# Order of work at the layer seams: weight halves, last squares, the sum and the root

## The edit

At a seam ScalarE casts the next layer's first piece ahead of input tiles 6 and 7, and GpSimd subtracts its low half ahead of the addition of square 5. Squares 6 and 7 move into the next layer, behind the second piece's cast, and their additions behind the second piece's low half. The first two outputs of a layer are made one after the other, where two layers made them together; the sum comes in the middle of the second output, and in `linear` the root always comes behind the cast of the third piece, with ScalarE's loop there unrolled.

```diff
--- before.py
+++ after.py
@@ -361,6 +361,14 @@
         pool.tensor_tensor(c.r[:], self.sq[:, 0, :] if k == 1 else c.r[:], self.sq[:, k % 4, :], ALU.add
                            ).then_inc(c.squares_added.sem, 1)
 
+    def last_squares(self, act):
+        for k in range(DT - 2, DT):
+            self.square(act, k)
+
+    def last_added(self, pool):
+        for k in range(DT - 2, DT):
+            self.add(pool, k)
+
     def ready(self, pe, k):
         pe.wait_ge(self.c.input_low.sem, self.c.input_low.at(k + 1))
 
@@ -584,7 +592,7 @@
     pairs, odd = nb // 2, nb % 2
     total = nb * np_
     (loads, halved), c.started = c.started, (len(then), 1) if then else (0, 0)
-    takes_second, fresh_root = halved < 2, not beside
+    takes_second = halved < 2
     if normal and normal.width or takes:
         halved = 2
     scaled, turned = scaled or takes, True
@@ -654,13 +662,11 @@
                     act.wait_ge(squares_added.sem, squares_added.at(max(i - 4, 1)))
                 act.activation(sq[:, i % 4, :], dst[:, i, :], ACT.Square).then_inc(c.squared.sem, 1)
 
-            def made_input(i, last=False):
+            def made_input(i):
                 act.wait_ge(c.bank_free.sem, c.bank_free.at(3 + i))
                 makes.high(act, i)
-                if i:
+                if 0 < i < nb - 1:
                     makes.square(act, i - 1)
-                if last:
-                    makes.square(act, i)
 
             def high_then(s):
                 nw = then[s].shape[1]
@@ -672,8 +678,7 @@
                 normal.scalar(act)
             if takes and takes_second:
                 split_second(c, act, wd, 2)
-            if takes and fresh_root:
-                takes.root(act)
+                takes.last_squares(act)
             if root_of or makes:
                 act.preload_act_table_set(LOG_AND_EXP)
             for k in range(kt if src else 0):
@@ -684,26 +689,28 @@
 
                 act.wait_ge(c.piece_free.sem, c.piece_free.at(1) + m)
                 act.copy(half(c.w_hi, s), raw(s)).then_inc(c.hi_done.sem, 1)
-                if takes and beside and m == 2:
+                if takes and m == 2:
                     takes.root(act)
                 if beside:
                     beside[1](act, m)
                 if root_of and q == np_ - 1 and i >= 2:
                     square(i - 2)
                 if makes and q == np_ - 1 and i:
+                    if i == nb - 1 and then:
+                        high_then(0)
                     for k in range(0 if i == max(1, halved // np_) else i - 1, i):
                         made_input(k)
             if beside:
                 for m in range(halved):
                     beside[1](act, m)
-            pieces(one, None if beside or root_of or makes else act.Fori, halved)
+            pieces(one, None if beside or root_of or makes or takes else act.Fori, halved)
             for m in range(nb, nb + 2 if beside else nb):
                 beside[1](act, m)
             if root_of:
                 square(nb - 2)
             if makes:
-                made_input(nb - 1, last=True)
-            if then:
+                made_input(nb - 1)
+            elif then:
                 high_then(0)
             if beside:
                 beside[1](act, nb + 2)
@@ -737,6 +744,7 @@
                 normal.gpsimd(pool)
             if takes and takes_second:
                 low_second(c, pool, wd)
+                takes.last_added(pool)
             for m in range(halved if more and more[2] else 0):
                 more[2](pool, m)
             pieces(one, None if root_of or makes or more and more[2] else pool.Fori, halved)
@@ -754,8 +762,8 @@
                 if tail:
                     pool.sem_inc(c.lo_done.sem, 2)
                 low_then(0)
-            for k in range(nb - 3, nb) if makes else ():
-                makes.add(pool, k)
+            if makes:
+                makes.add(pool, nb - 3)
 
         @block.tensor
         def _(pe):
@@ -775,14 +783,14 @@
                         normal.ready(pe, k)
                     elif first and takes:
                         takes.ready(pe, k)
+                    elif second and k == pt // 2:
+                        takes.sum(pe)
                     elif first:
 
                         pe.wait_ge(c.dve_done.sem, c.dve_done.at(k + 1))
                     mm = passes(pe, c.ps[:, bank0 + r, :], half(c.w_hi, s)[:, at], half(c.w_lo, s)[:, at],
                                 hi(q * pt + k), lo(q * pt + k), q == 0 and k == 0, q == np_ - 1 and k == pt - 1)
                 mm.then_inc(c.piece_free.sem, 1)
-                if takes and first:
-                    takes.sum(pe)
                 if takes and turned and second:
                     takes.turn(pe)
                 if more:
@@ -2187,6 +2195,7 @@
                         act.wait_ge(c.c_ready.sem, c.c_ready.at(1) + i)
                         act.activation(gate[:, r, :], gate[:, r, :], ACT.Silu).then_inc(c.act_done.sem, 1)
                     split_second(c, act, D, 4)
+                    x_in.last_squares(act)
                     high(1, 1)
                     x_in.root(act)
                     act.preload_act_table(ACT.Silu)
@@ -2213,6 +2222,7 @@
                             pool.tensor_tensor(c.w_lo[:, at], c.ring[:, u * SLOT:u * SLOT + D], c.w_hi[:, at].bitcast(F32),
                                                ALU.subtract).then_inc(c.lo_done.sem, 1)
                     low_second(c, pool, D)
+                    x_in.last_added(pool)
                     low(0, 2)
                     low(0, 3)
                     with pool.Fori(1, pairs) as p:
@@ -2242,14 +2252,14 @@
                     pe.wait_ge(c.lo_done.sem, c.lo_done.at(3))
                     for k in range(DT):
                         x_in.ready(pe, k)
-                        if k == 5:
+                        mm = tile(0, k)
+                    mm.then_inc(c.piece_free.sem, 1)
+                    pe.wait_ge(c.lo_done.sem, c.lo_done.at(4))
+                    for k in range(DT):
+                        if k == DT // 2:
                             x_in.sum(pe)
-                        for m in range(2):
-                            if k == 0 and m == 1:
-                                pe.wait_ge(c.lo_done.sem, c.lo_done.at(4))
-                            mm = tile(m, k)
-                            if k == DT - 1:
-                                mm.then_inc(c.piece_free.sem, 1)
+                        mm = tile(1, k)
+                    mm.then_inc(c.piece_free.sem, 1)
                     piece(0, 2)
                     piece(0, 3)
                     with pe.Fori(1, pairs) as p:
@@ -2528,15 +2539,15 @@
 
                 def first_latents():
                     pe.wait_ge(c.lo_done.sem, split_at(0))
-                    for k in range(DT):
-                        x_in.ready(pe, k)
-                        if k == 5:
-                            x_in.sum(pe)
-                        for x in range(2):
+                    for x in range(2):
+                        for k in range(DT):
+                            if x == 0:
+                                x_in.ready(pe, k)
+                            elif k == DT // 2:
+                                x_in.sum(pe)
                             at = slice(x * D + k * P, x * D + (k + 1) * P)
                             mm = passes(pe, c.ps[:, x, :], c.w_hi[:, at], c.w_lo[:, at], hh(k), hl(k), k == 0, k == DT - 1)
-                            if k == DT - 1:
-                                mm.then_inc(made.sem, 1)
+                        mm.then_inc(made.sem, 1)
 
                 first_latents()
                 pe.wait_ge(mats_loaded.sem, mats_loaded.at(16))
```

## The computation

```python
def rms_norm(x, w):
    xf = x.astype(jnp.float32)
    y = xf * lax.rsqrt(jnp.mean(xf * xf, axis=-1, keepdims=True) + NORM_EPS)
    return (y * w.astype(jnp.float32)).astype(x.dtype)

def swiglu(h, w_gate, w_up, w_down):
    return (jax.nn.silu(h @ w_gate) * (h @ w_up)) @ w_down

    for i in range(DEPTH):
...
            h = rms_norm(x, mix_norm_even[j])
            x = x + ssd_gla_layer(h, ...)
...
        x = x + swiglu(rms_norm(x, ffn_norm[i]), w_gate[i], w_up[i], w_down[i])
```

## Where the time went without the edit

| | |
|---|---|
| time, median of 3 runs | 3734.86 us (3732.55 to 3738.3) |
| profiled execution | 3736.19 us, span 3734.2 us |
| TensorE busy | 3568.3 us, 96% of the span |
| GpSimd, ScalarE busy | 1662.3 us (45%), 1388.6 us (37%) |
| TensorE's wait at line 544 for the low half of line 750 | 26.7 us in 4 places |
| mean granted TensorE clock | 0.985 |

### Profiler output for the unedited kernel

One profiled execution on the slowest core, in us unless ns is written; L12 is line 12 of the kernel. 1 busy time (PEld: TensorE's weight loads), 2 busy tenths in 40 slices (PEclk: granted clock), 3 DMA queues, 4 the chain that ended last, 5 costly groups with the idle time before them and its releaser, 6 DMA issues. The chain is left out here.

```text
span 3734.2 us, 50019 instructions
## 1 busy us (share of the span) xinstructions
PE 3568.3 (96%) x17323; PEld 2984.7 (80%) x17323; DVE 2011.2 (54%) x3589; ACT 1388.6 (37%) x2161; POOL 1662.3 (45%) x834
## 2 busy tenths in 40 slices
PE   7899889998998999998899999999999999999999
PEld 6668678886677888787688677779999999888887
DVE  6825334402552441117616122448899993688887
ACT  3333322223553222222211232333347995333333
POOL 4344354444205444442244254445786776444421
PEclk9999999999999999999999999999999999999999
DMA  5123122232002322231132122224778998999998
GB/s 170 37 88 96 40 90 95 92 99 95 23 12 90 99 97 93 82 96 34 34 113 85 51 80 88 87 94 140 255 246 276 382 372 328 339 361 362 361 361 270
DMA packets 275167, 580.18 MB, mean 155 GB/s; under 512 B 119712, under 2 KB 153888, under 8 KB 273616
## 3 DMA queue, kind: packets, MB, share of 16 engines
q1 hardware_dynamic: 238160, 444.07, 36.2%
q0 software_dynamic: 36864, 134.23, 10.0%
HBM read 523.66 MB, written 54.56 MB: 155 GB/s over the span
## 5 line engine op out<-in xcount | busy, mean ns | idle before, releaser
L544 PE MATMUL ps<-h_hi,w_hi 128*128 128x512 f32 x1752 | 697.3, 398 | 53.2 <-POOL w_lo L750 26.7
L728 POOL TENSOR_TENSOR w_lo<-ring,w_hi 128x1024 fp32r<-128x1024 f32 (+1 forms) x173 | 446.5, 2581 | 639.4 <-ACT w_hi L686 639.4
L545 PE MATMUL ps<-h_lo,w_hi 128*128 128x512 f32 x1752 | 688.2, 393 | 0.0
L546 PE MATMUL ps<-h_hi,w_lo 128*128 128x512 f32 x1752 | 687.5, 392 | 0.0
L686 ACT CAST w_hi<-ring 128x1024 fp32r<-128x1024 f32 (+1 forms) x173 | 191.7, 1108 | 678.6 <-PE ps L546 672.2
L544 PEld LDWEIGHTS ps<-h_hi,w_hi 128*128 128x128 f32 x1752 | 333.2, 190 | 134.7 <-POOL w_lo L750 28.4
L3606 POOL TENSOR_TENSOR w_lo<-ring,w_hi 128x1024 fp32r<-128x1024 f32 x142 | 358.8, 2532 | 154.2 <-ACT w_hi L3467 152.2
L3657 PE MATMUL ps<-h_hi,w_hi 128*128 128x384 f32 (+1 forms) x1152 | 398.5, 346 | 4.1 <-DVE h_lo L474 3.5
L3467 ACT CAST w_hi<-ring 128x1024 fp32r<-128x1024 f32 x270 | 283.2, 1049 | 308.3 <-PE ps L546 162.6
L3658 PE MATMUL ps<-h_lo,w_hi 128*128 128x384 f32 (+1 forms) x1152 | 393.5, 342 | 0.0
L545 PEld LDWEIGHTS ps<-h_lo,w_hi 128*128 128x128 f32 x1752 | 333.1, 190 | 72.0 <-issue 3.7
(11 more groups left out here) (446 smaller groups left out, 6895.5 us busy)
## 6 DMA issues: line engine op xcount, KB each, us to landing
ring<-in_expert_u SPq DMA_DIRECT2D x128, 512.0 KB
ring<-in_expert_v SPq DMA_DIRECT2D x128, 512.0 KB
ring<-in_w_gate_up SPq DMA_DIRECT2D x88, 512.0 KB
acts<-expert_gelu SPq DMA_DIRECT2D x128, 192.0 KB
gates<-peer_region SPq DMA_DIRECT2D x48, 512.0 KB
peer_region<-acts SPq DMA_DIRECT2D x128, 192.0 KB
peer_region<-gates SPq DMA_DIRECT2D x128, 192.0 KB
ring<-in_w_down SPq DMA_DIRECT2D x32, 704.0 KB
```

What stands on the lines that cost most here:

```text
L544: pe.matmul(out, w_hi, x_hi, start=start, stop=False)
L545: pe.matmul(out, w_hi, x_lo, start=False, stop=False)
L546: return pe.matmul(out, w_lo, x_hi, start=False, stop=stop)
L728: pool.tensor_tensor(half(c.w_lo, s), raw(s), half(c.w_hi, s).bitcast(F32), ALU.subtract).then_inc(c.lo_done.sem, 1)
```

## Forecast, written ahead of the run

TensorE, busy for 96% of the span, was taken as the bound. Gains of 13.0 us at each of two feed-forward seams, 7.6 attention, 8.3 third layer and some 3 opening, together 45 us, gave 3690 us, range 3678 to 3706.

## On the chip

Faster: a run takes 1.2% less time than it did.

The changed kernel takes 3689.91 us in the median (3689.25 to 3692.37) against 3734.93 us before: 45.0 us less, a ratio of 0.988 with a 95% interval of 0.9863 to 0.9897.

The account below looks back on a forecast made before the run.

Parts of the forecast that it names:

- The first wait goes: Seams: first piece is split while the last output is multiplied, ending waits of 5.9 us, 8.9 us at the attention.
- The feed-forward seams: Seams into the two feed-forward layers: both waits and the low clock go, 5.9 + 4.7 + 2.4 = 13.0 us each.
- The term for the clock: While TensorE restarts at a seam, its granted clock is 0.60, costing about 6.0 x 0.4 = 2.4 us.
- The attention seam: Seam into the latent attention: additions queue behind a 4.60 us subtraction; gain 8.9 + 2.4 - 3.7 = 7.6 us.
- The third layer's seam: Seam into the third layer: first wait and low clock go, 5.9 + 2.4 = 8.3 us.
- the opening: Kernel's opening: some 3 us gained of TensorE's 4.4 us wait for the sum of squares.
- The way to a slower kernel: Every seam: sum waits behind the second subtraction, clock falls mid output, about 3745 us; chance of slower 0.02.

## Review

### Why the prediction was right

**Main cause: TensorE no longer waits for weight halves at the layer seams, because ScalarE and GpSimd now split them ahead of work that is due later.** Of the 46.3 us that the span lost, 33.8 us are idle time of TensorE and 12.5 us busy time at the same number of matmuls. The latter is in the main the low clock behind the waits: behind the second wait at the first seam a matmul took 0.63 us at a granted clock of 0.50, against 0.39 us at 1.00. Casting the first piece early, as the only edit to the old kernel, took 3707.66 us, 27.2 us less; undoing that alone in the new kernel cost 25.5 us. Making the first two outputs of the feed-forward layers together again cost 12.9 us. What each seam gave is read below from the start of the input's last low half there to the same instruction at the next seam, before against after.

**The total.** Forecast were 3690 us and a gain of 45 us; measured were 3689.91 us and 45.0 us. The terms add up that well partly by chance, for they missed in both directions: the feed-forward seams and the opening gave 0.9, 0.6 and 1.1 us more than forecast, the attention seam and the third layer's 0.4 and 0.8 us less.

**The first wait goes (forecast 5.9 us at three seams, 8.9 at the attention).** Right. No wait for a first half is left. The order of ScalarE's program was the reason: at the first seam its cast stood at 488.52 us, behind two squares, although TensorE had given the slot's old piece back at about 480.3. It is now done at 477.4 of the new time line, ahead of the last input tiles. ScalarE's timeline (start, duration, instruction), before (first two lines) and after:

```profile
487.48 1.13 ACT L344 ACTIVATE sq<-xT 128x512 f32<-128x512 f32 x2
488.52 1.03 ACT L670 CAST w_hi<-ring 128x1024 fp32r<-128x1024 f32 x1
...
476.30 1.05 ACT L676 CAST w_hi<-ring 128x1024 fp32r<-128x1024 f32 x1 [2.61 <-PE ps L554]
```

The Trainium skill ("Trainium Architecture — The Big Picture", section "Inside one NeuronCore") says that each engine has an instruction stream of its own and that they meet only through semaphores. The trace agrees: with the cast moved in ScalarE's stream as the only edit, and no operation taken away, TensorE's four waits for the first half, 26.7 us, were gone.

**The feed-forward seams (forecast 13.0 us each).** Measured 13.9 and 13.6 us. The second half is ready 0.4 us before its product and the additions 0.4 us before the sum, so the cover by the first product's 24 matmuls (forecast 5.5 us, 5.4 in the trace) just suffices. The term for the clock was a little small. Forecast were 2.4 us from one window at 0.60; the window ahead of it, with 1.65 us of matmuls at 0.50, adds about 0.8 us (before; window, length, TensorE busy, granted clock, DMA):

```profile
492.00:498.00 6.00, 1.65 (x3) 0.50 0.30 87
```

**The attention seam (forecast 7.6 us, with a new 3.7 us wait for the sum).** Measured 7.2 us and a wait of 3.9 us. With the two additions put ahead of the 4.6 us subtraction the wait went, and the kernel took 3685.73 us. What the sum left out was the clock behind this wait. The changed kernel's windows there (window, length, TensorE busy, granted clock, DMA):

```profile
850.00:854.50 4.50, 0.94 (x5) 1.00 0.00 0
854.50:860.50 6.00, 5.68 (x16) 0.72 0.78 288
```

That is 6.0 x 0.28 = 1.7 us, a step that failed in size. When the third product starts, the seam has gained 6.3 us (15.7 us after the start of that last low half, against 22.1 before). The rest is luck: further on in this layer both kernels have the same waits, and the clock behind them differed. By the starts of the same matmuls this lost 1.1 us behind a 3.7 us wait and gained 1.4 us behind one of 3.2 us, where the clock had fallen to 0.50 before and stayed at 1.00 after, and 0.7 us behind one of 2.2 us.

**The third layer's seam (forecast 8.3 us) and the opening (forecast 3 us).** Measured 7.5 and 4.1 us; where the third layer's seam lost 0.8 us against the forecast was not followed. In the opening the wait for the sum fell from 4.4 to 1.7 us, and the second output ran at the full clock where it had run part of its way at half. Four kernels whose openings are alike reach the first seam up to 2.2 us apart, and in one of them, with only the first piece's cast late again, the sum waited for nothing and the clock read 0.76 from 20 to 30 us. So the opening's figure is rough, and no run changed the opening alone.

**The way to a slower kernel (the sum waits at every seam).** It did not come: the sum waits at the attention seam and in the opening only, 5.6 us together.

**The clock.** At the first seam the old kernel's granted clock was 0.50 and then 0.60 while TensorE restarted, and in the new kernel it is 1.00 throughout. The Trainium skill ("TensorE: Matmul & The Clock Gate", section "What's actually happening") says that the throttled state is the default and that activity releases it. The trace agrees: the old kernel's clock read 0.50 from 490 to 502 us, through two waits with three matmuls between them, and 1.00 from 503 us, when TensorE had gone back to work.

### What to carry to other kernels

At a seam between layers, look at the helper engines' program order: for every instruction ahead of the one that releases the bottleneck, ask by when its own result is needed. Work whose result is due one product later (here squares and additions for a sum) goes behind the operand that is due now, and outputs that share inputs are better made one after the other where the second one's weights come late. The same rule turns round where the operand is wide and due later: at the attention seam the two short additions belong ahead of the 4.6 us subtraction, which gave 3.3 us there.

### What the runs showed of the hardware

Part of the price of a wait comes behind it. In the 3.9 us wait of the changed kernel the granted clock still read 1.00 (850 to 854.5 us), and it fell to 0.72 over the next 6 us, when TensorE was busy again, so the wait cost some 1.7 us more than its length. The 4.2 us waits of the kernel with the feed-forward layers' first two outputs made together again did the same (0.72 over 6 us at the first seam), while a wait of 0.73 us at the attention seam, with the two additions ahead of the subtraction, left the clock at 1.00. In the old kernel's 5.9 us wait at the first seam the clock was at 0.50 before the wait had ended (490 to 492 us).

The same wait does not always have the same price. A 3.2 us wait for a ScalarE tile inside the attention, which no edit touched, stands in all six traces. In three of them (the kernel before, the one with only the first piece's cast late again, the one with the additions ahead) the clock fell to 0.50 behind it, and it took 9.7 us from there to TensorE's next wait of 0.4 us; in the other three the clock stayed at 1.00, and it took 8.3 us. So differences of 0.7 to 1.4 us between two traces lay in stretches that the edit left alone.

Where GpSimd's work and VectorE's low half overlapped, the one that began second took longer. The changed kernel's timeline at the second feed-forward seam (first three lines, overlapping) and at the third layer's seam (last two, apart):

```profile
1124.76 1.29 POOL L361 TENSOR_TENSOR root<-root,sq 128x512 f32<-128x512 f32 x1
...
1126.08 2.79 POOL L758 TENSOR_TENSOR w_lo<-ring,w_hi 128x1024 fp32r<-128x1024 f32 x1
...
1125.50 1.10 DVE L353 SCALAR_TENSOR_TENSOR h_lo<-xT,cols_sb,h_hi 128x512 fp32r<-128x512 f32 x1
...
1485.17 2.40 POOL L758 TENSOR_TENSOR w_lo<-ring,w_hi 128x1024 fp32r<-128x1024 f32 x1 [2.69 <-ACT w_hi L676]
...
1492.07 0.74 DVE L353 SCALAR_TENSOR_TENSOR h_lo<-xT,cols_sb,h_hi 128x512 fp32r<-128x512 f32 x1
```

The low half began 0.55 us before GpSimd's addition ended and took 1.10 instead of 0.74 us, while the addition took 1.29 us, no more than where nothing overlaps it. The subtraction began 0.52 us before the low half ended and took 2.79 instead of 2.40 us. With only the first piece's cast late again no subtraction lay beside this low half, only the addition, and it took 1.08 us all the same. The 0.4 us is as much as the slack ahead of the second product at the feed-forward seams; no run put such an overlap there.
